# When a layer's expert ranking reaches the DMA queue: the order table ahead of three low parts, its product inside the shared expert's matmuls

**Profiler page.** The page is one execution under the profiler, slowest core; times in us unless marked ns, Lnnn a source line. Parts: engine busy times, 40 slices in busy tenths (PEclk is TensorE's granted clock), DMA queues, the critical chain, the costliest instruction groups (busy, mean ns, idle before and its releaser), DMA issues.

```text
span 1257.7 us, 16869 instructions
## 1 busy us (share of the span) xinstructions
PE 1081.1 (86%) x6524; PEld 599.6 (48%) x6524; DVE 505.1 (40%) x1131; ACT 248.6 (20%) x575; POOL 0.4 (0%) x5
## 2 busy tenths in 40 slices
PE   8999999998787868687879999999778687968786
PEld 6887586544333334343326678655333333424332
DVE  3597975432313132223236887542322313222322
ACT  1031722111101010101023472221100101110101
POOL 0000000000000000000000000000000000000000
PEclk9999999998889888899899999999988988989998
DMA  9999998999999999999999927899999999999996
GB/s 346 393 410 412 407 364 361 414 424 430 425 427 429 425 424 429 423 428 426 424 415 397 405 99 276 355 411 422 429 426 427 427 427 425 430 423 429 424 424 280
DMA packets 86327, 502.22 MB, mean 399 GB/s; under 512 B 9545, under 2 KB 34022, under 8 KB 43494
## 3 DMA queue, kind: packets, MB, share of 16 engines
q1 hardware_dynamic: 85782, 500.91, 97.0%
q10 hardware_dynamic: 464, 0.20, 0.1%
HBM read 500.04 MB, written 1.05 MB: 398 GB/s over the span
## 4 chain that ended last, share of the span: by engine, by line
PE 48%; DMA 39%; DVE 6%; SPq 5%; issue 2%; ACT 0%; DVEq 0%
PE bank L810 40%; DMA w_gu<-in_moe_w_gate_up 24%; DMA xn_hT<-in_moe_w_gate_up 10%; PE bank L813 2%; SPq L628 2%; DMA w_dn<-in_moe_w_gate_up 2%; PE bank L1087 2%; DMA w_gu_x<-in_ada_w 2%; SPq L635 1%; PE bank L1296 1%; PE bank L937 1%; PE bank L1135 1%; DMA ring<-in_ada_w 1%; DVE ada_row L2084 1%; DVE s_sb L1841 1%
## 5 line engine op out<-in xcount | busy, mean ns | idle before, releaser
L810 PE MATMUL bank<-w_gu,ring 128*32 128x512 f32 (+1 forms) x1408 | 350.3, 661 | 109.5 <-DMA xn_hT<-in_moe_w_gate_up 57.0
L810 PEld LDWEIGHTS bank<-w_gu,ring 128*32 128x32 f32 (+1 forms) x1408 | 97.3, 130 | 294.0 <-issue 293.5
L1995 DVE TENSOR_TENSOR hh<-sg,bank 128x256 f32<-128x256 f32 x44 | 27.3, 621 | 402.1 <-ACT sg L1581 402.1
L810 PE MATMUL bank<-w_gu_x,ring 128*32 128x512 f32 (+1 forms) x320 | 162.4, 664 | 9.7 <-DMA w_gu<-in_moe_w_gate_up 9.7
L810 PE MATMUL bank<-xn_hT,ring 128*32 128x512 f32 (+1 forms) x304 | 129.4, 586 | 17.8 <-DMA w_gu<-in_moe_w_gate_up 17.8
L810 PE MATMUL bank<-w_dn,ring 128*32 128x512 f32 x208 | 106.8, 733 | 14.8 <-DMA w_gu<-in_moe_w_gate_up 14.8
L1581 ACT ACTIVATE sg<-bank 128x256 f32<-128x256 f32 x44 | 16.9, 384 | 483.4 <-PE bank L810 483.4
L2012 DVE SCALAR_TENSOR_TENSOR bank<-bank,w_slot,gate 128x512 f32<-128x512 f32 x88 | 66.6, 759 | 89.3 <-PE bank L810 89.1
L810 PE MATMUL bank<-sel,h_hi 128*128 128x256 f32 x352 | 87.8, 290 | 0.0
L810 PE MATMUL bank<-sel,h_lo 128*128 128x256 f32 x352 | 84.2, 279 | 0.0
L1461 ACT ACTIVATE y_hi<-bank 128x512 fp32r<-128x512 f32 x88 | 52.6, 597 | 153.9 <-DVE bank L2012 153.7
(11 more groups left out here) (311 smaller groups left out, 1487.1 us busy)
## 6 DMA issues: line engine op xcount, KB each, us to landing
w_gu<-in_moe_w_gate_up SPq DMA_DIRECT2D x56, 2048.0 KB, 24.6
w_gu<-in_moe_w_gate_up SPq DMA_DIRECT2D x48, 1024.0 KB, 12.7
ring<-in_moe_w_down SPq DMA_DIRECT2D x44, 1024.0 KB, 29.2
ring<-in_ada_w SPq DMA_DIRECT2D x36, 1024.0 KB, 11.4
w_gu_x<-in_moe_w_gate_up SPq DMA_DIRECT2D x16, 2048.0 KB, 26.1
w_gu<-in_moe_w_down SPq DMA_DIRECT2D x24, 1024.0 KB, 22.1
xn_hT<-in_moe_w_gate_up SPq DMA_DIRECT2D x10, 2048.0 KB, 30.9
w_dn<-in_moe_w_down SPq DMA_DIRECT2D x18, 1024.0 KB, 28.5
```

The costliest lines, as they stand in the source:

```text
L810: return nc.tensor.matmul(o, a, b, start=first, stop=last)
L1995: v.tensor_tensor(hh[:, :].rearrange("s (f p) -> s p f", f=FE // P), sg[:, :].rearrange("s (p f) -> s p f", f=FE // P), bank[b][:, FE:2 * ...
```

**Old kernel.**

- time, 3 runs: 1260.34 us (1259.62 to 1261.03)
- the profiled execution: its time, its span: 1259.55 us, 1257.7 us
- busy share of PE, DVE, ACT: 86%, 40%, 20%
- HBM traffic: 500.04 MB read, 398 GB/s over the span
- chain that ended last, by engine: PE 48%, DMA 39%, DVE 6%, SPq 5%
- the chain in layer 0's experts: PE pieces from 196.96 us up to 291 us, then mostly DMA pieces of 24 to 37 us from 292.58 us up to 606 us
- PE waits listed from 196 to 292 us: 0.3 us for `hhT`, 0.2 us for `chosen`
- DVE, from `keys` to the end of `hot` (layer 0): 201.57 to 202.72 us
- first gather on PE, 32 products (layer 0): from 201.80 to 205.78 us
- DMA from 245 to 290 us, every stretch: share 1.01 to 1.02, 421 to 431 GB/s

**Reference program.**

```python
def moe_ffn(h, w_router, router_bias, w_gate_up, w_down, shared_gate_up, shared_down):
    ...
    scores = jax.nn.sigmoid(jnp.einsum('nd,de->ne', xf, w_router,
                                       preferred_element_type=jnp.float32))
    sel = scores + router_bias.astype(jnp.float32)
    ...
    _, idx = lax.top_k(jnp.where(emask, sel, -jnp.inf), TOP_K)
    w = jnp.take_along_axis(scores, idx, axis=1)
    w = w / jnp.sum(w, axis=-1, keepdims=True) * ROUTED_SCALE
    routed = routed_experts(xf, idx, w, w_gate_up, w_down)
    shared = swiglu(xf, shared_gate_up, shared_down)
    return (routed + shared).reshape(B, S, D)
```

**Modification.** In both layers: DVE makes only the first low part before the ranks; then `slot_of`, the ranks and `hot`, then `sel`, then the integer row, and only after that the other three low parts. The order product on PE stands between the two halves of the second shared gate-up block, into another bank, and waits for a new semaphore `hot`. The first gather is split by parts: all its products with the high parts come first, then those with the low part of each token tile as it becomes ready; its number of products is the same. PE's waits for `order` and for the flags change places.

```diff
--- before.py
+++ after.py
@@ -1017,11 +1017,11 @@
                         last = tr(bank[j][:, k * P:(k + 1) * P], hT[:, 4 * half + k, ti * P:(ti + 1) * P])
                     last.then_inc(sem("h_ps"), 1)
 
-                def shared_gate_up(j, f, b):
+                def shared_gate_up(j, f, b, ks=range(KT)):
                     w = use(("sgu", l, j))
-                    for k in range(KT):
+                    for k in ks:
                         last = mm(bank[b][:, f * N:(f + 1) * N], w[:, k, f * P:(f + 1) * P], hT[:, k, :], k == 0, k == KT - 1)
-                    if f == FE // P - 1:
+                    if f == FE // P - 1 and ks[-1] == KT - 1:
                         used(("sgu", l, j), last)
 
                 pe.wait_ge(sem("gate_sb"), 6 * l + 2)
@@ -1036,7 +1036,10 @@
                 for ti in range(NT):
                     last = mm(bank[5][0:E, E:E + 1], chosen[:, ti, :], const("ones")[:, 0:1], ti == 0, ti == NT - 1)
                 last.then_inc(sem("ranks"), 1)
-                shared_gate_up(0, 1, 6)
+                shared_gate_up(0, 1, 6, range(KT // 2))
+                pe.wait_ge(sem("hot"), l + 1)
+                mm(bank[5][0:1, 2 * E:3 * E], const("row")[0:E, :], hot[:, :], True, True).then_inc(sem("tables_ps"), 1)
+                shared_gate_up(0, 1, 6, range(KT // 2, KT))
 
                 def gather_half(i, half, banks=(4, 7)):
 
@@ -1047,6 +1050,17 @@
                             for h in (h_hi, h_lo):
                                 last = mm(o, h[:, ti, 4 * half + kk, :], sel[:, ti, :], ti == 0 and h is h_hi,
                                           ti == NT - 1 and h is h_lo)
+                    last.then_inc(sem(f"gath_done{l}"), 1)
+
+                def first_gather(half, banks):
+
+                    for h, ti, low in ((h_hi, 0, 0), (h_hi, 1, 0), (h_lo, 0, 2), (h_lo, 1, 4)):
+                        if half == 0 and h is h_lo:
+                            pe.wait_ge(sem("h_dve"), 4 * l + low)
+                        for kk in range(4):
+                            last = nc.tensor.matmul(bank[banks[kk // 2]][:, (kk % 2) * N:(kk % 2 + 1) * N], h[:, ti, 4 * half + kk, :],
+                                                    sel[:, ti, :], start=h is h_hi and ti == 0 and kk % 2 == 0, stop=h is h_lo and ti == 1,
+                                                    skip_group_check=True)
                     last.then_inc(sem(f"gath_done{l}"), 1)
 
                 def gather_pair(p):
@@ -1145,11 +1159,10 @@
                                              start=False, stop=False, skip_group_check=True)
 
                 pe.wait_ge(sem("h_act"), 4 * l + 4)
-                pe.wait_ge(sem("h_dve"), 4 * l + 4)
-                gather_half(0, 0)
-                gather_half(0, 1, (2, 3))
-                pe.wait_ge(sem("tables_sb"), 3 * l + FLAGS_SB)
-                mm(bank[1][0:1, 0:E], const("row")[0:E, :], hot[:, :], True, True).then_inc(sem("tables_ps"), 1)
+                pe.wait_ge(sem(f"sel_ready{l}"), 1)
+                first_gather(0, (4, 7))
+                first_gather(1, (2, 3))
+                pe.wait_ge(sem("order"), l + 1)
                 gate_up(0)
 
                 pe.wait_ge(sem("w_of"), l + 1)
@@ -1160,7 +1173,7 @@
                     last = tr(bank[6][0:E, N + ti * P:N + (ti + 1) * P], w_of[:, ti, :])
                 last.then_inc(sem("tables_ps"), 1)
 
-                pe.wait_ge(sem("order"), l + 1)
+                pe.wait_ge(sem("tables_sb"), 3 * l + FLAGS_SB)
                 mm(bank[1][0:E, 128:131], const("tri")[0:E, 0:E], flag[:, 0:3], True, False)
                 mm(bank[1][0:E, 129:131], const("ones")[0:E, 0:E], flag[:, 0:2], False, False)
                 mm(bank[1][0:E, 130:131], const("ones")[0:E, 0:E], flag[:, 0:1], False, True)
@@ -1898,11 +1911,13 @@
                 for ti in range(NT):
                     link(V, v.match_replace(left[:, ti, :], etop[:, ti, :], choice[:, ti, :], -3e38))
                 v.tensor_tensor(chosen[:, :, :], left[:, :, 0:E], choice[:, :, 0:E], ALU.not_equal).then_inc(sem("chosen"), 1)
-                for j in range(4):
+
+                def low_rows(j):
                     dve.wait_ge(sem("h_act"), 4 * l + j + 1)
                     v.tensor_tensor(interleaved(h_lo, j), in_order(bank[j]), interleaved(h_hi, j).bitcast(F32), ALU.subtract)\
                         .then_inc(sem("h_dve"), 1)
 
+                low_rows(0)
                 dve.wait_ge(sem("ranks"), 2 * l + 1)
                 link(V, v.scalar_tensor_tensor(out=slot_of[:, :, :], in0=bank[4][:, 0:NT * E].rearrange("p (t e) -> p t e", t=NT),
                                                scalar=1.0, in1=chosen[:, :, :], op0=ALU.add, op1=ALU.mult))
@@ -1937,9 +1952,6 @@
                                                ALU.mult)
                     last.then_inc(sem(f"selw_ready{l}"), 1)
                     dve.wait_ge(sem(f"selw_ready{l}"), i + 1)
-
-                select(0)
-
 
                 dve.wait_ge(sem("ranks"), 2 * l + 2)
                 v.scalar_tensor_tensor(out=keys[:, 0, :], in0=bank[5][0:E, 0:E], scalar=float(E), in1=const("bonus_row", E),
@@ -1949,7 +1961,12 @@
                                                in1=const("bonus_col", E), op0=ALU.mult, op1=ALU.add))
                 link(V, v.tensor_scalar(keys[:, 1, :], keys[:, 0, :], count[:, 1:2], None, ALU.is_gt))
                 link(V, v.tensor_reduce(rank[:, 0:1], keys[:, 1, :], AX_X, ALU.add))
-                v.tensor_scalar(hot[:, :], const("rank_of", E), rank[:, 0:1], None, ALU.is_equal)
+                v.tensor_scalar(hot[:, :], const("rank_of", E), rank[:, 0:1], None, ALU.is_equal).then_inc(sem("hot"), 1)
+                select(0)
+                dve.wait_ge(sem("tables_ps"), 5 * l + ORDER_PS)
+                v.tensor_copy(tab_i[:, 0:E], bank[5][0:1, 2 * E:3 * E]).then_inc(sem("order"), 1)
+                for j in range(1, 4):
+                    low_rows(j)
 
                 v.tensor_scalar(rank[:, 1:2], rank[:, 0:1], float(LAST_WIDE) + 0.5, -32.0, ALU.is_lt, ALU.mult)
                 link(V, v.tensor_scalar(rank[:, 2:3], rank[:, 0:1], float(FIXED), -32.0, ALU.is_equal, ALU.mult))
@@ -1967,8 +1984,6 @@
                 for ti in range(NT):
                     last = v.tensor_scalar(w_of[:, ti, :], w_of[:, ti, :], rden[:, ti:ti + 1], ROUTED_SCALE, ALU.mult, ALU.mult)
                 last.then_inc(sem("w_of"), 1)
-                dve.wait_ge(sem("tables_ps"), 5 * l + ORDER_PS)
-                v.tensor_copy(tab_i[:, 0:E], bank[1][0:1, 0:E]).then_inc(sem("order"), 1)
                 dve.wait_ge(sem("tables_ps"), 5 * l + TABT_PS)
                 v.tensor_copy(flat(rtT[:, :, :]), bank[6][0:E, :]).then_inc(sem("tables_sb"), 1)
                 dve.wait_ge(sem("tables_ps"), 5 * l + PLACES)
```

**Effect.** New time over old: 1.0017, so close to no change.

| | before | after |
|---|---|---|
| time, median of 22 runs each | 1260.03 us (1259.31 to 1261.41) | 1262.36 us (1260.11 to 1264.30) |
| ratio | | 1.0017, 95% interval 1.0011 to 1.0022 |
| span of the profiled execution | 1257.7 us | 1260.6 us |
| busy time of PE, DVE, ACT | 1081.1, 505.1, 248.6 us | 1079.7, 505.3, 248.7 us |

The account below looks back on a forecast made before the run. PE was taken to bound 196 to 292 us, the DMA the layer from 292 us on. With the 3.5 us a layer given back, PE's plus 0.2 us a layer, 0.4 in all, gave 1260.7 us, range 1257.3 to 1262.8.

Parts of the forecast that it names:

- the gain in transfer time is given back before it reaches the end: Hole in the DMA at 206 to 208 us: closing most of it gains some 3.5 us a layer, expected to be given back.
- only two loads could use the early table: Order table at about 200.9 us, some 5 us earlier: only two loads can use it; the others wait for PE.
- the dip at 241 to 243 us: Queue runs dry there, at 303 and 270 GB/s; transfers 3.5 us earlier make the DMA wait 3.5 us longer for PE.
- the way in which the time would have ended at 1253.5 us: Rival: dip at 241 us is slow transfers, 3.5 us kept in both layers; class faster by over 0.2% given 0.16.
- everything behind starts when it did before: Loads behind the dip at 241 to 243 us: the DMA's 3.5 us longer wait leaves their start unchanged.
- PE's own shift: PE's delay up to 240 us, taken as what counts: plus 0.2 us a layer, plus 0.4 us in all.
- only moves: Order product on PE, 0.27 us: it changes place, with no cost of its own counted.
- the gather stands about 0.3 us for the last low part: First gather on PE: last low part comes at about 203.8 us, wanted near 203.5, so PE stands about 0.3 us.
- The likeliest class, within 0.2%: Whole kernel time within 0.2% of before: chance 0.73, against 0.16 for faster by over 0.2% and 0.11 for slower.

**Why the prediction was right, and where its sum was wrong.**

**Main cause of the outcome.** The kernel is 2.1 us slower by the ratio, 1.0017, for two reasons that cost about 1.0 us each when measured alone. PE reaches its first gate-up 0.35 us later in each layer, and the loads wait for PE up to about 240 us: all but the first two are issued about 0.4 us later. And the two table loads that come 3.3 us earlier put the transfers ahead of PE's releases, where nothing can use it: the queue runs thin, and its pieces slow. With the changed order of PE and DVE but the table loads held at their old time the kernel took 1260.92 us, 1.0 us over the kernel before on that chip; with the old order and only the loads let go early, fixed experts in place of the ranked ones, it took 1260.95 us, again 1.0 us over. All 11 runs of either lie above the median of the kernel before, so each costs something. Its size is less certain: each ratio has an interval of 1.0000 to 1.0018. That the two add up to the loss of both together supports it.

**Right: the gain in transfer time is given back before it reaches the end.** The prediction said that only two loads could use the early table and that the rest wait for PE to read their units. The trace shows it: the table is ready 5.4 us sooner, two loads go 3.3 us sooner, and all behind them go 0.41 us later. Of the 1.38 MB gained from 206 to 211 us nothing is left at 244 us.

**Right in substance: the dip at 241 to 243 us is a queue that has run down.** The prediction had the DMA wait there for PE; the way in which the time would have ended at 1253.5 us was that this dip is slow transfers and the 3.5 us are kept. With the table loads of the kernel before held back by 3.55 us, the dip was gone (426 and 418 GB/s in place of 303 and 270) and the time rose by 6.1 us, 3.07 us a layer. So the dip depends on what is queued. But the queue was not idle: 303 GB/s stood beside a DMA share of 1.06, so slow pieces are part of the dip, and the two readings do not exclude each other. The kernel before was already at its knee: just late enough to lose from any more delay, with nothing to win from less.

**Missed: where and how it is given back.** The prediction had the transfers run ahead at full rate until 241 us, wait there and start again as before, at no cost. They lost the lead between 211 and 226 us instead, load by load: each load that PE released found little left in the queue (one load still on its way when the one of 213.59 us was issued, two before the change), and the rate fell to between 292 and 412 GB/s with the DMA share at 0.90 to 1.06. The step of the sum that failed is "everything behind starts when it did before", priced at 0; by the run with only the loads early it measured some 0.5 us a layer, 1.0 us in all. In all traces with the loads ahead of PE, 92 to 151 pieces of 8 KB a layer took over 400 ns in this part (309 ns is usual); 27 to 64 did where the loads came at their old time or later and PE had no added products. The page "DMA: Bandwidth & Descriptors" of the Trainium skill, section "Bandwidth", lists 341 GB/s for a single transfer of 1 MB and 425 GB/s for one of 16 MB, measured on another issuing path. The trace agrees in kind: 421 to 431 GB/s in the filled queue, 292 to 360 GB/s where about one load of 1 MB was left in it. Whether for the same reason is not shown.

**Mis-sized: PE's own shift.** The prediction took 0.2 us a layer: the order product "only moves", and the gather stands about 0.3 us for the last low part (why 0.2 and not 0.3, it does not say). It measured 0.35 us. The product costs 0.29 us in the middle of the shared block, and its removal after the gather saved 0.21 us of that. The gather by parts lost that again: 0.31 us from its first product to the next one against 0.21 us before, and about 0.15 us of waiting for the low part, half of what was forecast.

**Missed: what one us of PE is worth.** The prediction carried PE's shift to the end one to one. With 2.36 us of idle products put on PE ahead of the first gate-up, and the first table loads on time, the kernel took 6.3 us more, 3.2 us a layer or 1.34 us per us (1.04 to 1.95 by the interval): the delay is passed on whole, and the queue runs thin besides. By that, PE's 0.35 us a layer are worth 0.7 to 0.94 us, which fits the 1.0 us of the run with the loads held.

The predicted 1260.7 us was 1.7 us low and inside the stated range, 0.4 us below its upper end. The likeliest class, within 0.2%, held, though the loss is clear of the noise. The direction and the way of it were foreseen; the size was not, 0.4 us against 2.1, and that the range held owes as much to its width as to the sum.

**Open.** Why pieces slow in a thin queue (the slow ones with a median of about 0.6 us and up to 2.0 us in place of 0.31) is not shown; no run tells the start of a transfer from contention between the few loads at hand. Nor does the slow stretch account for the landings by itself. In the trace of the changed kernel the load that PE waits for at 289 us is 2.6 us late only in the last of its 16 parts, the others at most 0.9 us, and 1.5 us of this come in one step at 273 to 277 us, in a full queue. In all eight traces an instruction fetch of about 1.0 us and a piece of 773 or 774 ns behind it stand at that place, 1.5 us in all over the usual piece. They move the last landing by 1.5 and 1.0 us in the two traces of the changed kernel, by 0.8 us with only the loads early, by 0.3 us before the change and with the loads held back, and not at all in the other three. That this goes by whether they fall on the DMA engine that is already behind is argued: the records do not name the engine. With the first two loads let go 2.1 us early, in place of 4, the loss was 0.6 us, with an interval that holds both zero and 1.0 us.

**What to carry to other kernels.**

Where loads are released by the engine that reads their buffers, ask which release refills the queue when it runs empty: time gained ahead of that point is not kept, and time lost on the releasing engine is passed on whole. Before moving a table or a flag ahead, count how many loads can use it and how much is queued behind them; two loads against a stream of 1 MB releases were worth nothing here. Price a small product by the gap that it leaves at each place in the stream of large ones (here 0.29 us in the shared block, 0.21 us behind the gather), not as work that only moves. And when one load lands late, look at its parts before blaming the rate: here fifteen of the 16 came at most 0.9 us later, the last 2.6.

**What the hardware showed that was not expected.**

A DMA share of 1 doesn't mean full rate: 1.06 with 328 GB/s stood beside 1.02 with 431 GB/s in the same 3 us length. One long hole leaves few slow pieces, a queue that is refilled load by load many: with the table loads 3.55 us late, 27 and 31 slow pieces; with them 4 us early, 117 and 151. A load is there with the last of its 16 landings, and these can spread: from the first to the last 2.0 us before the change and 4.2 us after, at the same load and nearly the same volume. And the changed kernel spread more: 1260.1 to 1264.3 us over 22 runs, against 1259.3 to 1261.4 us before; why is not shown.
